# Moving the query's convolution, silu and norms of a gated DeltaNet head into the scan of the head before

## The diff under test

Taps two to four of the next head's query convolution go from behind the scan into scan steps one to three. Silu and square of the query go from the middle of the next head into steps four and five, and the 18 decay exponentials from steps two to seven into steps five to eight. The matmuls that sum the query's squares come at the start of the head, into another bank, and the key-query products ahead of the projection of the next value instead of between its groups. Of the z projection three units more stand ahead of the triangular joins, one less directly ahead of the scan, and one less in each of steps four and five. The last two copies of z out of PSUM are made earlier. Head zero makes its decays before its key norms.

```diff
@@ -389,7 +389,7 @@
                     elif k == 1:
                         sp.wait_ge(S["vt_mm"], H * NG)
                     elif k == 2:
-                        sp.wait_ge(S["ssq_mm"], H)
+                        sp.wait_ge(S["z2"], H - 1)
                     else:
                         sp.wait_ge(S["gl_mm"], k - NL + 1)
                     sp.dma_start(wlast[k % NL], A["w_mod"][0, k * P:(k + 1) * P, 2 * D:3 * D]
@@ -620,7 +620,6 @@
             def branch_sums(h):
                 act.wait_ge(S["ov"], (h + 1) * STEPS * DIRS)
                 act.wait_ge(S["o0"], h + 1)
-                act.wait_ge(S["ssq_mm"], h + 1)
                 for t in range(NT):
                     src = kacc[:, 0, :] if t == 0 else bank[(t - 1) // 4][:, (t - 1) % 4 * P:((t - 1) % 4 + 1) * P]
                     act.activation(cb_[:, t * P:(t + 1) * P], src, ACT.Square, accum_out=sso[:, t:t + 1]
@@ -707,6 +706,8 @@
             for g in range(1, NG):
                 evac(2, g, row_of(-1, 1))
             act.wait_ge(S["cum_exp"], 4)
+            for n in range(NI):
+                decays(0, n)
 
             for h in range(H):
                 last = h == H - 1
@@ -716,11 +717,6 @@
                     act.activation(kn[:, t, :], bank[2 + t // TG][:, t % TG * P:(t % TG + 1) * P], ACT.Square,
                                    accum_out=ssk[:, t:t + 1]).then_inc(S["ssk"], 1)
                 act.wait_ge(S["ssk"], (h + 1) * NT)
-                if h:
-                    z_out(h - 1, 2)
-                else:
-                    for n in range(NI):
-                        decays(0, n)
                 for g in range(NG):
                     act.activation(kn[:, TG * g:TG * (g + 1), :], v3(bank[2 + g][:, 0:GW]), ACT.Copy
                                    ).then_inc(S["kn"], 1)
@@ -755,10 +751,7 @@
                 values(2)
                 if h:
                     z_silu(h - 1)
-                    silu(h, 2)
                 next_key(h, 2)
-                if h:
-                    square_q(h)
                 if not last:
                     first_tap(h + 1, 0)
                     high(block_of(h, 2))
@@ -811,9 +804,9 @@
                     silu(h + 1, 0)
                 back_out(2, 0)
                 back_out(2, 1)
+                z_out(h, 0)
                 back_out(3, 0)
                 back_out(3, 1)
-                z_out(h, 0)
                 high(X1 if last else block_of(h + 1, 0))
                 for s in range(STEPS):
                     for d in range(DIRS):
@@ -839,11 +832,15 @@
                             first_tap(h + 1, 2)
                         elif s == 1:
                             silu(h + 1, 1)
-                        for n in range(*((0, 0), (0, 0), (0, 2), (2, 5), (5, 8), (8, 11), (11, 14), (14, NI), (0, 0))[s]):
+                        elif s == 4:
+                            silu(h + 1, 2)
+                        elif s == 5:
+                            square_q(h + 1)
+                        for n in range(*((0, 0), (0, 2), (2, 7), (7, 13), (13, NI))[max(s - 4, 0)]):
                             decays(h + 1, n)
                     if s == STEPS // 2:
                         z_out(h, 1)
-                    elif last and s == STEPS - 1:
+                    elif s == STEPS - 1:
                         z_out(h, 2)
             branch_sums(H - 1)
             z_silu(H - 1)
@@ -974,7 +971,10 @@
                 query = lambda t: q2[:, tile_at(t):tile_at(t) + P]
                 value = lambda t: v2[:, tile_at(t):tile_at(t) + P]
 
-                pe.wait_ge(S["silu"], order(h, 0) + 1)
+                pe.wait_ge(S["sq_q"], h + 1)
+                for t in range(NT):
+                    mm = pe.matmul(bank[5][:, t:t + 1], cb_[:, tile_at(t):tile_at(t) + P], ones, start=True, stop=True)
+                mm.then_inc(S["ssq_mm"], 1)
                 for g in range(NG):
                     turned(bank[2 + g], key, g).then_inc(S["kt"], 1)
 
@@ -985,6 +985,7 @@
 
                 if h == 0:
                     project(block_of(h, 0), 0)
+                pe.wait_ge(S["ssq"], h + 1)
                 gram(0, bank[5])
                 project(block_of(h, 0), 0 if h else 1)
                 pe.wait_ge(S["kn"], h * NG + 1)
@@ -1006,20 +1007,13 @@
                     pe.wait_ge(S["u"], h * 2 * NG + 6)
                     for g, b in enumerate((3, 0, 1)):
                         branch_turned(h - 1, g, bank[b])
-                project(block_of(h, 1), 0)
-                project(block_of(h, 1), 1)
-                pe.wait_ge(S["silu"], 3 * h + 3)
                 for g, b in enumerate((4, 5, 2)):
                     pe.wait_ge(S["vt"], h * NG + g + 1)
                     for t in range(TG * g, TG * (g + 1)):
                         mm = pe.matmul(bank[b][:, t % TG * P:(t % TG + 1) * P], key(t), query(t), start=True, stop=True)
                     mm.then_inc(S["kq_mm"], 1)
-                pe.wait_ge(S["sq_q"], h + 1)
-                for t in range(NT):
-                    mm = pe.matmul(bank[2][:, 3 * P + t:3 * P + t + 1], cb_[:, tile_at(t):tile_at(t) + P], ones,
-                                   start=True, stop=True)
-                mm.then_inc(S["ssq_mm"], 1)
-                project(block_of(h, 1), 2)
+                for g in range(NG):
+                    project(block_of(h, 1), g)
                 if not last:
                     for g in range(NG):
                         project(block_of(h, 2), g)
@@ -1032,10 +1026,8 @@
                                            start=(k == 0), stop=(k == KT - 1))
                         mm.then_inc(S["gl_mm"], 1)
 
-
-                pre, mid, tiles = (0, 6, 3) if last else (1, 3, 1)
-                if pre:
-                    project(block_of(h, 3), 0, range(0, pre))
+                if not last:
+                    project(block_of(h, 3), 0, range(0, 4))
                 pe.wait_ge(S["uz"], (h + 1) * Q)
                 if h:
                     pe.wait_ge(S["fin"], h * NF)
@@ -1047,7 +1039,7 @@
                     elif n == NG:
                         if last:
                             pe.wait_ge(S["gl_row"], 2)
-                        project(block_of(h, 3), 0, range(pre, mid))
+                        project(block_of(h, 3), 0, range(0 if last else 4, 6))
                         pe.wait_ge(S["w1p"], (h + 1) * 2)
                         pe.wait_ge(S["w1d"], (h + 1) * 2)
                     if n >= NG:
@@ -1068,7 +1060,7 @@
                                            start=True, stop=True)
                         mm.then_inc(S["it"], 1)
 
-                project(block_of(h, 3), 0, range(mid, mid + 2))
+                project(block_of(h, 3), 0, range(6, KT))
                 pe.wait_ge(S["mt_out"], h * 2 * NG + NG)
                 pe.wait_ge(S["kqt"], (h + 1) * NG * DIRS)
                 back(1, 0)
@@ -1076,22 +1068,19 @@
                 pe.wait_ge(S["w2c"], h * 4 + 4)
                 pe.wait_ge(S["w2p"], h * 4 + 4)
                 back(1, 1)
-                project(block_of(h, 3), *((1, range(0, 2)) if last else (0, range(5, 7))))
+                project(block_of(h, 3), 1, range(0, 2))
                 pe.wait_ge(S["it_out"], h * 10 + 1)
-                pe.wait_ge(S["ssq"], h + 1)
                 back(2, 0)
                 pe.wait_ge(S["it_out"], h * 10 + 2)
                 back(2, 1)
-                project(block_of(h, 3), *((1, range(2, 3)) if last else (0, range(7, KT))))
+                project(block_of(h, 3), 1, range(2, 3))
                 pe.wait_ge(S["it_out"], h * 10 + 4)
                 back(3, 0)
                 pe.wait_ge(S["it_out"], h * 10 + 6)
                 back(3, 1)
 
-                if not last:
-                    project(block_of(h, 3), 1, range(0, 1))
-                units = [(g, k) for g in range(1, NG) for k in range(KT)][tiles:]
-                per_step = (2, 2, 2, 2, 2, 2, 1, 1, 1) if not last else (1, 2, 1, 2, 1, 2, 1, 2, 1)
+                units = [(g, k) for g in range(1, NG) for k in range(KT)][3:]
+                per_step = (2, 2, 2, 2, 1, 1, 1, 1, 1) if not last else (1, 2, 1, 2, 1, 2, 1, 2, 1)
 
                 def fill(s):
                     first = sum(per_step[:s])
@@ -1193,7 +1182,6 @@
 
             def norms(h):
                 dve.wait_ge(S["osq"], (h + 1) * NT)
-                dve.wait_ge(S["ssq"], h + 1)
                 dve.scalar_tensor_tensor(out=osum[:, :], in0=sso[:, :], scalar=1.0 / P, in1=ssq[:, h % 2, :],
                                          op0=ALU.mult, op1=ALU.add).then_inc(S["osum"], 1)
 
@@ -1313,13 +1301,17 @@
 
             def query_norms(h):
                 dve.wait_ge(S["ssq_mm"], h + 1)
-                dve.tensor_scalar(ssq[:, h % 2, :], bank[2][:, 3 * P:3 * P + NT], P * EPS, P * EPS * EPS, ALU.mult,
+                dve.tensor_scalar(ssq[:, h % 2, :], bank[5][:, 0:NT], P * EPS, P * EPS * EPS, ALU.mult,
                                   ALU.add).then_inc(S["ssq"], 1)
 
-            conv(0, 1, range(TAPS))
```

(14 more changed lines are left out.)

## What the kernel has to compute

```python
proj = h @ p['w_in']                    # q, k, v, z of branch A, x and z of branch B, gate columns
qkv = silu(dwconv_centred(qkv, conv_a_w, conv_a_b))     # four taps
q = l2norm(heads(q)); k = l2norm(heads(k)); v = heads(v)
# per direction and head, in chunks:
decay = exp(where(incl, g[..., :, None] - g[..., None, :], -inf))
a_mat = where(strict, (kb @ k.T) * decay, 0.0)
u, w = triangular_solve(a_mat + eye, [v * beta, kb * exp(g)])
qk = (q @ k.T) * decay
def step(s, xs):                        # the scan over chunks
    v_new = u_c - w_c @ s
    o_c = (q * exp(g)) @ s + qk @ v_new
    s = s * exp(g_last) + kd_c.T @ v_new
o = rmsnorm(o_f + flip(o_b)) * silu(z)
```

## Where the time went without the edit

| | before |
|---|---|
| time, median of 3 runs | 1613.11 us (1610.73 to 1616.46) |
| time of the profiled execution | 1616.46 us |
| its span | 1614.7 us |
| TensorE matmuls busy | 1580.1 us (98%) |
| TensorE weight loads busy | 1507.4 us (93%) |
| VectorE busy | 1001.1 us (62%) |
| ScalarE busy | 802.5 us (50%) |
| GpSimd busy | 351.6 us (22%) |
| mean granted TensorE clock | 0.991 |

### Profiler output for the unedited kernel

How to read it: one execution, slowest core, us unless ns; L and a number is a source line. 1 busy time by engine, 2 the same in 40 slices (tenths; PEclk the granted TensorE clock), 3 DMA queues, 4 the chain that set the end, 5 groups by cost and what they waited for, 6 DMA issues and landing times. The chain is left out here.

```text
span 1614.7 us, 25061 instructions
## 1 busy us (share of the span) xinstructions
PE 1580.1 (98%) x9938; PEld 1507.4 (93%) x9938; DVE 1001.1 (62%) x1729; ACT 802.5 (50%) x1659; POOL 351.6 (22%) x273
## 2 busy tenths in 40 slices
PE   8999999999999999999998999999999999999997
PEld 3699999999999999999968999999999999999886
DVE  2569788796868879686835574573475641333444
ACT  5255665746556574656633765366456630311211
POOL 2031323212222321122210212221121212143110
PEclk9999999999999999999999999999999999999999
DMA  9120212121111212112240122121122261353123
GB/s 328 55 63 27 73 43 88 31 75 43 42 73 43 88 31 90 28 42 72 84 128 29 46 76 76 55 70 54 53 76 61 94 219 40 113 162 123 54 79 131
DMA packets 115999, 127.27 MB, mean 79 GB/s; under 512 B 6477, under 2 KB 97446, under 8 KB 115882
## 3 DMA queue, kind: packets, MB, share of 16 engines
q1 hardware_dynamic: 115594, 125.34, 24.4%
q10 hardware_dynamic: 288, 0.33, 0.1%
HBM read 105.56 MB, written 20.09 MB: 78 GB/s over the span
## 5 line engine op out<-in xcount | busy, mean ns | idle before, releaser
L124 PE MATMUL mb<-h_hi,w_hi 128*128 128x384 f32 x1088 | 364.7, 335 | 5.4 <-PEq L156 3.4
L126 PE MATMUL mb<-h_hi,w_lo 128*128 128x384 f32 x1088 | 364.3, 335 | 0.0
L125 PE MATMUL mb<-h_lo,w_hi 128*128 128x384 f32 x1088 | 364.1, 335 | 0.0
L124 PE MATMUL db<-h_hi,w_hi 128*128 128x384 f32 x808 | 285.9, 354 | 7.0 <-ACT padded_rows L553 4.4
L126 PE MATMUL db<-h_hi,w_lo 128*128 128x384 f32 x808 | 272.5, 337 | 0.0
L125 PE MATMUL db<-h_lo,w_hi 128*128 128x384 f32 x808 | 271.9, 337 | 0.0
L1702 POOL TENSOR_TENSOR w_lo<-w,w_hi 128x1024 fp32r<-128x1024 f32 x47 | 127.7, 2717 | 470.1 <-ACT w_hi L1732 470.1
L124 PEld LDWEIGHTS mb<-h_hi,w_hi 128*128 128x128 f32 x1088 | 204.8, 188 | 6.3 <-issue 3.6
L125 PEld LDWEIGHTS mb<-h_lo,w_hi 128*128 128x128 f32 x1088 | 204.8, 188 | 0.0
L126 PEld LDWEIGHTS mb<-h_hi,w_lo 128*128 128x128 f32 x1088 | 204.7, 188 | 0.0
L124 PEld LDWEIGHTS db<-h_hi,w_hi 128*128 128x128 f32 x808 | 153.2, 190 | 10.2 <-issue 3.3
(11 more groups left out here) (307 smaller groups left out, 2923.8 us busy)
## 6 DMA issues: line engine op xcount, KB each, us to landing
w<-in_w_in SPq DMA_DIRECT2D x48, 512.0 KB, 4.1
d_dt<-decay_rows SPq DMA_DIRECT2D x16, 576.0 KB, 5.3
d_qg<-decay_rows SPq DMA_DIRECT2D x16, 512.0 KB, 7.6
w<-in_w_gate SPq DMA_DIRECT2D x16, 512.0 KB, 4.1
branch_a<-d_kq SPq DMA_DIRECT2D x8, 576.0 KB, 3.2
branch_b<-l_z SPq DMA_DIRECT2D x8, 576.0 KB, 2.8
merge_gates_b<-l_gates SPq DMA_DIRECT2D x8, 576.0 KB, 5.2
m_in<-merge_gates_b SPq DMA_DIRECT2D x8, 576.0 KB, 3.8
```

The costliest lines, as they stand in the source:

```text
L124: pe.matmul(out, hi, rhi, start=(k == 0), stop=False)
L125: pe.matmul(out, hi, rlo, start=False, stop=False)
L126: return pe.matmul(out, lo, rhi, start=False, stop=(last and stop))
```

## On the chip

The edit cost 0.9% of the run time.

The changed kernel took 1628.03 us (median of 4 runs, 1625.86 to 1629.79) against 1611.97 us before, a ratio of 1.009 (95% interval 1.0075 to 1.0106): slower by about 16 us. Its profiled execution took 1628.87 us, span 1627.1 us.

A forecast was written before the change was run, and what follows sets the result against it. TensorE was taken to set the time in branch A's head loop. The terms, 7 x (1.0 + 0.6 + 0.5 - 0.5) - 1 = about +10 us, gave 1623 us, slower by 0.6%, range 1611 to 1632 us.

The forecast's parts named there:

- That TensorE sets the time: In branch A's head loop TensorE's matmuls run almost without a gap, so the change can only win or make TensorE waits.
- The 94.7 us that the prediction gives for a head: In branch A's head loop, the time after which one head repeats before the change: 94.7 us.
- Taps in the scan, 1.0 us a head: Three VectorE query taps in scan steps one to three lengthen each from 3.39 to 3.72 us, 1.0 us a head lost.
- ScalarE's step five, 0.6 us a head: Table load and two decays beside the 1.16 us square overrun scan step five by 0.9 us; TensorE loses 0.6 us.
- The unit that covered the wait ahead of the scan, 0.5 us a head: The projection unit covering the wait for the last copies ahead of the scan goes elsewhere, losing 0.5 us a head.
- VectorE's solve gains time, but no wait of TensorE hangs on it.: VectorE's solve gains time from the change, but this shortens no TensorE wait; no size was given.
- Won in the middle of a head, 0.5 us: Without query silu and square between key group copies, a 0.34 us wait goes; about 0.5 us a head with pipelined matmuls.
- Head zero, 1 us won: In head zero the change wins perhaps 1 us.
- The strongest way to the other side: Moved units and earlier query work close hidden TensorE gaps at head boundary and triangular blocks: about 1606 us; faster 0.11.

## Afterwards

### Why the prediction was right, and where its terms were off

The main cause of the 16 us is the place of the query convolution's three taps on VectorE: in the scan they delay the operand that TensorE's next product needs. With the taps cut to one column, which leaves their work out, and all else left as changed, the kernel took 1615.26 instead of 1628.03 us, and each of seven scans 27.40 instead of 29.15 us: 7 x 1.75 = 12.3 us of the loss. Behind the scan, before the change, the same taps appear in no listed wait of TensorE; no run moved them back there with the rest as changed. The other losses are ScalarE's work in scan step five (the query's square, a table load and two decays: 7 x 0.63 = 4.4 us by the trace) and head zero's decays (2.2 us), and all other parts of the change together win 2 us.

- **"Slower, 1623 us, between 1611 and 1632."** The direction and the range held, at 1628.03 us. The sum, +10 us, fell 6 us short of the loss: the taps cost 5 us and head zero's reordering 3 us more than their terms, and by luck 1.8 us won in the last head, which had no term, made up for a part of that. That TensorE sets the time, so that whatever holds it back is paid in full, held too: with the taps cut to one column, the square one step earlier and head zero's decays put back, the kernel took 1610.05 us, 2 us less than before the change. The 94.7 us that the prediction gives for a head is the length of head three, one of two heads with a fallen clock; the other middle heads took 93.1 to 93.3 us. No term of the sum used it.

- **Taps in the scan, 1.0 us a head.** The mechanism was right and the size too small: 1.75 us. I took 0.33 us a tap from the last head, where a tap stands in a two-unit step, and took each tap for a cost of its own step. But a tap comes at the end of VectorE's work for a step, and what it delays is the next one. The third tap, issued in step three, hits step four, which the change had left with one unit: 3.72 us instead of 2.87, 0.85 us instead of 0.33. The trace of the kernel before held this already. In its last head, steps three, four and five each stand behind a tap; they have two, one and two units and start 3.71 to 3.72 us apart all the same (TensorE's timeline, starts of steps three to six):

```profile
852.92 0.65 PE L1120 MATMUL db<-d_state,d_k 128*128 128x128 f32 x4
...
856.63 0.65 PE L1120 MATMUL db<-d_state,d_k 128*128 128x128 f32 x4
...
860.35 0.65 PE L1120 MATMUL db<-d_state,d_k 128*128 128x128 f32 x4
...
864.07 0.65 PE L1120 MATMUL db<-d_state,d_k 128*128 128x128 f32 x4
```

  So a tap does not add a fixed price: it sets the length of the step behind it, and its price is what that step would have taken less. The first two taps cost 0.45 us instead of 0.33. The program makes VectorE wait for the end of each of them, and does not for the third (VectorE's timeline of the changed kernel, head three: the first tap and the third, each with the next operation):

```profile
477.43 1.42 DVE L1164 SCALAR_TENSOR_TENSOR d_q<-padded_rows,par,d_q 128x1155 f32<-128x1155 f32 x1
478.88 0.61 DVE L1416 SCALAR_TENSOR_TENSOR d_vnu<-db,gates,d_vt 128x128 f32<-128x128 f32 x2
...
485.11 1.42 DVE L1164 SCALAR_TENSOR_TENSOR d_q<-padded_rows,par,d_q 128x1155 f32<-128x1155 f32 x1
486.44 0.60 DVE L1416 SCALAR_TENSOR_TENSOR d_vnu<-db,gates,d_vt 128x128 f32<-128x128 f32 x2
```

  From the start of the tap to the start of the next operation it is 1.45 us with that wait and 1.33 us without, as also in the last head, whose taps have no such wait. The Trainium skill ("VectorE: DVE Perf Modes", "The DRAIN you can't avoid") tells of eight copies for which a semaphore after each cost nothing extra; the trace differs here, by these 0.12 us. The same section says that a next operation that is not held starts earlier, and there the trace agrees: without the wait it began 0.09 us before the listed end of the tap.

- **ScalarE's step five, 0.6 us a head.** Right: 0.63 us, by the scans of the kernel with the square one step earlier (28.52 instead of 29.15 us); that kernel's median, 1626.94 us, does not show it clear of noise. The 0.6 us was a guessed share of an overrun put at 0.9 us; ScalarE was 0.73 us late. In the changed kernel TensorE waits for it in the next step:

```profile
494.62 0.74 PE L1095 MATMUL db<-d_vn,d_kq 128*128 128x128 f32 x4 [0.35 <-ACT d_vn L820]
```

  The load of the function table took 1.28 us, and the next exponential began 1.30 us after the load. The Trainium skill ("ScalarE: Activation LUTs", "What ACT_TABLE_LOAD costs") gives 1283 ns for the load, which agrees, and a drain of about 1380 ns beside it, which this trace does not show: the `d_vn` or square ahead of the load ends within 0.03 us of its start.

- **The unit that covered the wait ahead of the scan, 0.5 us a head.** Right: the part from the first "back" join to the scan lost a unit of 0.52 us and took 11.54 us as before, with a listed wait of 0.57 us in each of the seven heads. What the step missed is that the unit does not come back for nothing. With all moved units put back, a middle head was only 0.26 us shorter, head zero 1.9 us longer, and the kernel took 1630.77 us: TensorE then came to the joins before the solved blocks were copied, and waited for GpSimd instead.

- **"VectorE's solve gains time, but no wait of TensorE hangs on it."** This held in heads one to six of the changed kernel and failed in head zero, where TensorE waited 1.46 us at the joins for GpSimd's copies of the solved blocks. With the units put back it waited for them in heads one to six too, about 0.5 us each.

- **Won in the middle of a head, 0.5 us.** Nearly right, 0.7 us: three units of 0.52 us were added ahead of the joins, and the part from the head's start to the joins grew by 0.86 us, not 1.56. The wait for the late copy of a key group is gone from the list in heads one to six.

- **Head zero, 1 us won.** Wrong: it became 5.5 us longer. Beyond the losses of every scan, its decays now stand on ScalarE ahead of the key norms, while they still wait for GpSimd's selected rows; the norms began at 124.25 us instead of 115.23 us (1.9 us of it because the query's sums now stand ahead of the key's transposes), and VectorE's solve and the joins came late. With the decays put back behind the norms, the part from the head's start to the joins took 50.42 instead of 52.65 us, 2.2 us less. I had counted the reordering as free, without looking at what the decays wait for. Of the 5.5 us, the scan's two losses make 2.4 us, the decays 2.2 us, and the wait ahead of the scan 0.5 us (this head had no late copy of a key group whose loss could pay for it); the remaining 0.4 us is not traced.

- **The last head** became 1.8 us shorter (110.16 to 108.33 us), which the prediction did not count. A wait of 0.94 us for a copy in its middle is gone; the rest I have not traced to single waits.

- **The strongest way to the other side**, gaps closed that the trace hides, did not come: all that the change won is the 0.7 us in each of heads one to six and the last head's 1.8 us.

### What to carry to other kernels

When work of an engine that is only half busy is moved into a chain that passes from engine to engine, price it by the step that waits for it next, with the filler work that this step will have after the change, and not by the engine's share of busy time. Here a step behind a tap took 3.72 us with two units of filler and with one, so the tap was cheap where the step was long (0.33 us) and dear where it was short (0.85 us). Idle time that lies in pieces of 0.3 to 0.9 us inside such a chain doesn't take in an operation of 1.4 us, while behind the scan no listed wait of TensorE was for the same taps. And filler taken from one wait may already be covering another: putting it back here only moved the wait.

### What the runs showed of the hardware that I had not expected

In some heads TensorE's granted clock fell in the "back" joins, in every kernel's profiled execution but that of the changed one: in two heads of eight before the change, in one or two in each experiment. Stretches of head three of the kernel before (stretch, us, busy time of each engine, then the granted clock, the DMA share and GB/s):

```profile
450.40:453.40 3.00, 3.00 (x37) 2.99 (x36) 2.96 (x3) 0.40 (x1) 0.00 (x0) 1.00 0.75 295
453.40:459.10 5.70, 5.70 (x45) 5.66 (x44) 5.30 (x4) 2.79 (x5) 3.96 (x2) 0.70 0.82 301
459.10:463.50 4.40, 4.39 (x45) 4.07 (x43) 2.37 (x2) 2.47 (x6) 0.58 (x2) 1.00 0.04 9
```

The clock was full through 36 matmuls of 32 columns, and then fell: the projections behind them start 0.32 us apart instead of 0.173, which is the lower of the two levels, 1.2 instead of 2.4 GHz.

```profile
453.41 0.51 PE L124 MATMUL db<-h_hi,w_hi 128*128 128x384 f32 x1
453.72 0.52 PE L125 MATMUL db<-h_lo,w_hi 128*128 128x384 f32 x1
454.04 0.52 PE L126 MATMUL db<-h_hi,w_lo 128*128 128x384 f32 x1
```

The part from the first "back" join to the scan took 13.11 us in such a head and 11.54 us in others with the same matmuls in the same order, so a fall costs 1.57 us. The Trainium skill ("TensorE: Matmul & The Clock Gate", "What's actually happening") says of this clock gate that it was measured at these two levels only; the two spacings of the same matmuls agree. Why some heads are hit and others not stays open; no run here was made for it. For a comparison of single executions it means that 1.6 us a head can come or go without a change in the program.
